# The first mixer: the convolution's gates at the inner norm's statistics, rotation by pairs of heads, and later convolution products between attention steps

## What was changed

The weight plan moves the convolution's input and output gate: the first half of a_u comes after a_gc, and the second half and all of a_gb (48 tiles) after the values. TensorE sums the squares of both inner norms between the two halves of a_gc, in two banks; VectorE does both norms in one run of eight steps. The rotation product of a pair of heads is issued one query group after that pair's queries, and its rotation has a buffer of its own (a_rope). The 48 late tiles are laid between the attention steps, six in each of the first eight; VectorE convolves the second half and applies both output gates in steps 3 to 8. The mixer's output goes to a_c_high and a_c_low in place of h_high and h_low, which the late products still read; so the output projection is written out here with the same order of products. The core of the diff:

```diff
...
-    feature_major(("a_u",), "a_w_in", 0, spans(2 * CONV_W, 4), n_rows=D, per=2)
-    feature_major(("a_gb",), "a_w_in", 0, spans(0, 4), n_rows=D, per=2)
+    def pair_of(name, first, g):
+        feature_major((name, g), "a_w_in", 0, spans(first + 2 * P * g, 2), n_rows=D, together=True)
+    pair_of("a_u", 2 * CONV_W, 0)
...
+    pair_of("a_u", 2 * CONV_W, 1)
+    pair_of("a_gb", 0, 0)
+    pair_of("a_gb", 0, 1)
...
+A_WOVEN, A_WOVEN_TO = 6, 8
...
+        act.activation(t.sq[:, 0:6, 0:SEQ], t.a_qn[:, :, :], ACT.Square).then_inc(s.inner_squared, 1)
+        act.wait_ge(*sig.emptied("a_ckv", 0))
+        act.activation(t.sq[:, 6:8, 0:SEQ], t.a_kvn[:, :, :], ACT.Square).then_inc(s.inner_squared, 1)
         weights.behind("a_ckv", 0)
         weights.behind("a_kr", 0)
-        weights.behind("a_gc", 1)
-
-        def inner_norm(i, src, k0, n_t, width):
-            act.activation(t.sq[:, 0:n_t, 0:SEQ], src[:, :, :], ACT.Square).then_inc(s.inner_squared, 1)
-            act.wait_ge(s.inner_summed, i + 1)
-            root(bank(6)[:, 0:SEQ], width, t.mT[:, 3, 0:SEQ], t.mT[:, 4, 0:SEQ]).then_inc(s.inner_root, 1)
-            for k in range(k0, k0 + n_t):
-                act.wait_ge(s.inner_scaled, k + 1)
-                act.copy(t.a_c_high[:, k, :], src[:, k - k0, :]).then_inc(s.inner_rounded, 1)
-        for i in range(3):
-            act.wait_ge(*sig.emptied("a_cq", i))
-        inner_norm(0, t.a_qn, 0, 6, Q_RANK)
-        weights.behind("a_u", 1)
-        act.wait_ge(*sig.emptied("a_ckv", 0))
-        inner_norm(1, t.a_kvn, 6, 2, KV_RANK)
-        weights.behind("a_gb", 1)
+        weights.behind("a_gc", 0)
+        act.wait_ge(s.inner_summed, 2)
+        for i, width in enumerate((Q_RANK, KV_RANK)):
+            root(bank(6 + i)[:, 0:SEQ], width, t.mT[:, 3 + i, 0:SEQ], t.mT[:, 5 + i, 0:SEQ]).then_inc(s.inner_root, 1)
...
+        def between(i):
+            if 1 <= i <= A_WOVEN_TO:
+                weights.beyond(("a_v",), A_WOVEN * i)
+            if i in (7, 9):
+                act.wait_ge(*sig.emptied("a_gb", (i - 7) // 2))
+                for k in (i - 7, i - 6):
+                    act.copy(t.a_c_high[:, k, :], t.a_yc[:, k, :]).then_inc(s.y_rounded, 1)
 
         def head_out(u):
             if u % 2:
                 act.wait_ge(s.unit_weighed, u + 1)
-                act.copy(t.h_high[:, 4 + u // 2, X1], bank(4 + u // 2 % 2)[:, 0:SEQ]).then_inc(s.y_rounded, 1)
-        causal_units(0, A_UNITS, t.a_units, head_out)
+                act.copy(t.a_c_high[:, 4 + u // 2, :], bank(4 + u // 2 % 2)[:, 0:SEQ]).then_inc(s.y_rounded, 1)
+        causal_units(0, A_UNITS, t.a_units, head_out, between)
...
+        for k in range(KD):
+            gain = gains[0][:, k:k + 1] if k < 6 else gains[1][:, k - 6:k - 5]
+            dve.scalar_tensor_tensor(inner(k), inner(k), gain, t.mT[:, 3 if k < 6 else 4, 0:SEQ], ALU.mult, ALU.mult).then_inc(s.inner_scaled, 1)
+            if k:
+                inner_low(k - 1)
+            if k == 5:
+                gate_in(1)
+                weights.behind("a_gc", 1)
...
+        queries(0)
+        weights.behind("a_q", 0)
+        convolve(0, (0, 1))
+        convolve(1, (0, 1))
+        weights.behind("a_q", 1)
+        rope(0)
+        queries(2)
+        weights.behind("a_q", 2)
+        rope(1)
+        weights.behind("a_q", 3)
+        rope(2)
+        keys(0)
+        weights.behind("a_k", 0)
+        rope(3)
+        keys(1)
+        weights.behind("a_k", 1)
+        convolve(2, (0, 1))
         weights.behind("a_v")
-        for k in range(4):
-            y_low(k + 1, k, X1, t.a_yc[:, k, :])
+
+        def between(i):
+            if 1 <= i <= A_WOVEN_TO:
+                weights.beyond(("a_v",), A_WOVEN * i)
+            if i == 3:
+                conv_in(1)
+            if i in (4, 5, 6):
+                convolve(i - 4, (2, 3))
+            if i == 6:
+                gate_out(0)
+            if i == 8:
+                gate_out(1)
...
-        project("a_gc", 4, hk, SEQ)
-
-        def inner_stats(i, n_t):
+
+        def gate_in(g):
+            wait_free("a_gc", g)
+            for i in range(2):
+                product(bank(sig.banks.bank["a_gc", g])[:, SEQ * i:SEQ * i + SEQ], hk, ("a_gc", g) if i else ())
+        gate_in(0)
+        for i, first, n_t in ((0, 0, 6), (1, 6, 2)):
             pe.wait_ge(s.inner_squared, i + 1)
             for k in range(n_t):
-                ins = matmul(bank(6)[:, 0:SEQ], t.ones[:, :], t.sq[:, k, 0:SEQ], k == 0, k == n_t - 1)
+                ins = matmul(bank(6 + i)[:, 0:SEQ], t.ones[:, :], t.sq[:, first + k, 0:SEQ], k == 0, k == n_t - 1)
             ins.then_inc(s.inner_summed, 1)
-        inner_stats(0, 6)
-        project("a_u", 4, hk, SEQ)
-        pe.wait_ge(s.inner_scaled, 1)
-        inner_stats(1, 2)
-        project("a_gb", 4, hk, SEQ)
+        gate_in(1)
...
+        def conv_part(name, g, k, i):
+
+            if (k, i) == (0, 0):
+                wait_free(name, g)
+            ins = multiply(bank(sig.banks.bank[name, g])[:, SEQ * i:SEQ * i + SEQ], w.take(), hk[k], (k, i) == (0, 0), k == KD - 1)
+            w.finished(ins, *((name, g) if (k, i) == (KD - 1, 1) else ()))
+        for k in range(KD):
+            conv_part("a_u", 0, k, 0)
+            conv_part("a_u", 0, k, 1)
         inner = [(t.a_c_high[:, k, :], t.a_c_low[:, k, :]) for k in range(KD)]
         pe.wait_ge(s.inner_low, 6)
-        project("a_q", 8, inner[0:6], SEQ)
-        wait_emptied("a_q", 4)
-        for pair in range(4):
+
+        def queries(g):
+            wait_free("a_q", g)
+            for i in range(2):
+                product(bank(sig.banks.bank["a_q", g])[:, SEQ * i:SEQ * i + SEQ], inner[0:6], ("a_q", g) if i else ())
+
+        def swap(pair):
             wait_free("a_rope", pair)
+            pe.wait_ge(*sig.emptied("a_q", pair))
             pe.matmul(bank(sig.banks.bank["a_rope", pair]), t.const("rope_swap")[0:MLA_QD, :],
                       t.a_qT[0:MLA_QD, 2 * pair:2 * pair + 2, :].rearrange("p h t -> p (h t)"),
                       start=True, stop=True).then_inc(s.rot_turned, 1)
+
+        def keys(g):
+            wait_free("a_k", g)
+            for i in range(2):
+                product(bank(sig.banks.bank["a_k", g])[:, SEQ * i:SEQ * i + SEQ], inner[6:8], ("a_k", g) if i else ())
+        queries(0)
+        queries(1)
+        swap(0)
+        queries(2)
+        swap(1)
+        queries(3)
+        swap(2)
         pe.wait_ge(s.inner_low, 8)
-        project("a_k", 4, inner[6:8], SEQ)
+        keys(0)
+        swap(3)
+        keys(1)
...
+        woven = [(name, g, k, i) for name, g in (("a_u", 1), ("a_gb", 0), ("a_gb", 1)) for k in range(KD) for i in range(2)]
+
+        def between(i):
+            for part in woven[A_WOVEN * i:A_WOVEN * i + A_WOVEN]:
+                conv_part(*part)
...
```

More of the change, by code:

```diff
@@ L416, in evacuation_plan, with at @@
     e = Evacuations()
-    e.stage(range(6), of("a_cq", 3, dve) + of("a_ckv", 1, dve) + of("a_kr", 1, dve)
-            + of("a_gc", 2, dve) + of("a_u", 2, dve) + of("a_gb", 2, dve) + of("a_swap", 1, dve)
-            + of("a_q", 4, ["dve", "act"]) + of("a_rope", 4, dve) + of("a_k", 2, dve) + of("a_v", 2, act))
+    def at(name, i, by, b):
+        return (name, i), by, b
+    e.stage((), [at("a_cq", i, "dve", i) for i in range(3)]
+            + [at("a_ckv", 0, "dve", 3), at("a_kr", 0, "dve", 4), at("a_gc", 0, "dve", 5), at("a_gc", 1, "dve", 0),
+               at("a_swap", 0, "dve", 1), at("a_u", 0, "dve", 2),
+               at("a_q", 0, "dve", 3), at("a_q", 1, "act", 4), at("a_rope", 0, "dve", 0), at("a_q", 2, "dve", 5), at("a_rope", 1, "dve", 1),
+               at("a_q", 3, "act", 7), at("a_rope", 2, "dve", 2), at("a_k", 0, "dve", 4), at("a_rope", 3, "dve", 3), at("a_k", 1, "dve", 5),
+               at("a_v", 0, "act", 6), at("a_v", 1, "act", 7), at("a_u", 1, "dve", 6), at("a_gb", 0, "dve", 7), at("a_gb", 1, "dve", 6)])
     e.stage((2, 0, 4, 5, 3, 1), of("c_z", 2, dve) + of("c_k", 2, dve) + of("c_v", 2, act)
@@ L860, in mixer_a @@
         weights.behind("a_cq")
+        for i in range(3):
+            act.wait_ge(*sig.emptied("a_cq", i))
+        act.activation(t.sq[:, 0:6, 0:SEQ], t.a_qn[:, :, :], ACT.Square).then_inc(s.inner_squared, 1)
+        act.wait_ge(*sig.emptied("a_ckv", 0))
+        act.activation(t.sq[:, 6:8, 0:SEQ], t.a_kvn[:, :, :], ACT.Square).then_inc(s.inner_squared, 1)
         weights.behind("a_ckv", 0)
         weights.behind("a_kr", 0)
[L863 to L878 removed]
+        weights.behind("a_gc", 0)
[3 more added lines that the diff above has]
+        for k in range(KD):
+            if k == 4:
+                weights.behind("a_gc", 1)
+            src = t.a_qn[:, k, :] if k < 6 else t.a_kvn[:, k - 6, :]
+            act.wait_ge(s.inner_scaled, k + 1)
+            act.copy(t.a_c_high[:, k, :], src).then_inc(s.inner_rounded, 1)
         act.wait_ge(s.a_k_roped, 1)
@@ L881, in mixer_a @@
```

(116 more changed lines are left out.)

10 lines of the change are left out of this document (5 added, 5 removed).

## The computation

```python
def mixer_a(xn, w_in, conv_w, q_norm, w_q_up, kv_norm, w_kv_up, w_out):
    b, s, _ = xn.shape
    proj = xn @ w_in
    ...
    g_b, g_c, hv, c_q, c_kv, k_r = jnp.split(proj, [o1, o2, o3, o4, o5], axis=-1)
    y_conv = g_b * short_conv(g_c * hv, conv_w)
    pos = jnp.arange(s)
    q = (rms_norm(c_q, q_norm) @ w_q_up).reshape(b, s, MLA_HEADS, MLA_NOPE + MLA_ROPE)
    q = jnp.concatenate([q[..., :MLA_NOPE], rope(q[..., MLA_NOPE:], pos)], axis=-1)
    kv = (rms_norm(c_kv, kv_norm) @ w_kv_up).reshape(b, s, MLA_HEADS, MLA_NOPE + MLA_V)
    k_rope = jnp.broadcast_to(rope(k_r[:, :, None, :], pos), (b, s, MLA_HEADS, MLA_ROPE))
    k = jnp.concatenate([kv[..., :MLA_NOPE], k_rope], axis=-1)
    v = kv[..., MLA_NOPE:]
    y_mla = dense_causal_attention(q, k, v).reshape(b, s, MLA_HEADS * MLA_V)
    return jnp.concatenate([y_conv, y_mla], axis=-1) @ w_out
```

## Baseline

| | before |
|---|---|
| median of 3 runs | 1181.28 us (1178.7 to 1183.87) |
| the profiled execution's own time | 1181.27 us |
| its span | 1180.0 us |
| TensorE matmul (PE) busy | 1095.3 us, 93% |
| VectorE (DVE) busy | 721.7 us, 61% |
| ScalarE (ACT) busy | 534.1 us, 45% |
| granted TensorE clock, mean | 0.953 |
| one low-part split of eight tiles on VectorE (L1238) | 1223 ns |

### Profiler output for the unedited kernel

One profiled execution on the slowest core, in us unless ns is written; L12 is line 12 of the kernel. 1 busy time (PEld: TensorE's weight loads), 2 busy tenths in 40 slices (PEclk: granted clock), 3 DMA queues, 4 the chain that ended last, 5 costly groups with the idle time before them and its releaser, 6 DMA issues.

```text
span 1180.0 us, 18943 instructions
## 1 busy us (share of the span) xinstructions
PE 1095.3 (93%) x7878; PEld 1009.0 (86%) x7878; DVE 721.7 (61%) x1332; ACT 534.1 (45%) x918; POOL 19.5 (2%) x28
## 2 busy tenths in 40 slices
PE   7999789999998889999899999899999899998886
PEld 7898489999998787778799999899878669797876
DVE  4677657655557657775765555677737635645443
ACT  4443544544445234564454444444325534235542
POOL 0010000000002000000000000000000010000000
PEclk8999899999999988999999999999989979899888
DMA  8425142655552331112454555333332214222101
GB/s 332 179 72 179 36 143 72 219 209 180 181 212 74 141 144 41 68 37 98 161 210 179 184 186 192 118 128 124 130 107 103 77 42 173 107 107 99 69 13 36
DMA packets 22900, 152.27 MB, mean 129 GB/s; under 512 B 2360, under 2 KB 4552, under 8 KB 5152
## 3 DMA queue, kind: packets, MB, share of 16 engines
q1 hardware_dynamic: 20784, 144.71, 34.5%
q10 hardware_dynamic: 1632, 4.64, 1.1%
q0 software_dynamic: 400, 1.72, 0.4%
HBM read 150.00 MB, written 1.07 MB: 128 GB/s over the span
## 4 chain that ended last, share of the span: by engine, by line
PE 79%; DVE 12%; ACT 6%; issue 3%; DMA 1%; ACTq 0%; DVEq 0%
PE psum L2161 69%; DVE weights_low L1238 3%; ACT weights_high L712 2%; PE psum L2325 1%; PE psum L2324 1%; PE psum L2433 1%; PE psum L2335 1%; DMA params<-params_dram 1%; PE psum L2579 1%; PE psum L2581 1%; PE psum L2607 0%; DVE c_k L1338 0%; ACT d_prob L1048 0%; PE psum L2468 0%; DVE c_blocks L1554 0%
## 5 line engine op out<-in xcount | busy, mean ns | idle before, releaser
L1238 DVE TENSOR_TENSOR weights_low<-weight_ring,weights_high 128x1024 fp32r<-128x1024 f32 x273 | 330.4, 1223 | 230.5 <-ACT weights_high L712 228.0
L2161 PE MATMUL psum<-operand_high,weights_high 128*128 128x256 f32 (+1 forms) x1304 | 390.9, 300 | 30.2 <-DVE weights_low L1238 11.4
L712 ACT CAST weights_high<-weight_ring 128x1024 fp32r<-128x1024 f32 x273 | 282.8, 1046 | 256.8 <-PE psum L2161 235.6
L2161 PE MATMUL psum<-operand_high,weights_low 128*128 128x256 f32 (+1 forms) x1304 | 375.0, 288 | 0.0
L2161 PE MATMUL psum<-operand_low,weights_high 128*128 128x256 f32 (+1 forms) x1304 | 375.0, 288 | 0.0
L2161 PEld LDWEIGHTS psum<-operand_high,weights_high 128*128 128x128 f32 x1304 | 253.7, 195 | 36.2 <-issue 15.3
L2161 PEld LDWEIGHTS psum<-operand_low,weights_high 128*128 128x128 f32 x1304 | 252.9, 194 | 2.1
L2161 PEld LDWEIGHTS psum<-operand_high,weights_low 128*128 128x128 f32 x1304 | 253.2, 194 | 0.0
L2161 PE MATMUL psum<-hidden_high,weights_high 128*128 128x256 f32 x512 | 144.0, 281 | 0.0
L2161 PE MATMUL psum<-hidden_low,weights_high 128*128 128x256 f32 x512 | 143.1, 280 | 0.0
L2161 PE MATMUL psum<-hidden_high,weights_low 128*128 128x256 f32 x512 | 143.1, 279 | 0.0
(11 more groups left out here) (370 smaller groups left out, 1501.4 us busy)
## 6 DMA issues: line engine op xcount, KB each, us to landing
weight_ring<-weights_dram SPq DMA_DIRECT2D x137, 1024.0 KB, 4.9
constants<-constants_dram ACTq DMA_DIRECT2D x1, 2152.0 KB, 8.1
d_bias<-by_distance_dram POOLq DMA_DIRECT2D x1, 1664.0 KB, 7.6
residual<-x_t_dram ACTq DMA_DIRECT2D x2, 512.0 KB, 7.4
out_t<-squares SPq DMA_DIRECT2D x2, 512.0 KB, 3.1
constants<-constants_dram ACTq DMA_DIRECT2D x1, 945.0 KB, 9.5
params<-params_dram ACTq DMA_DIRECT2D x1, 347.0 KB, 8.3
identity<-constants_dram ACTq DMA_DIRECT2D x1, 64.0 KB, 7.9
```

What stands on the lines that cost most here:

```text
L712: nc.scalar.copy(t.w_high[:, n % SPLITS, :], raw).then_inc(s.weights_rounded, 1)
L1238: nc.vector.tensor_tensor(t.w_low[:, n % SPLITS, :], raw, t.w_high[:, n % SPLITS, :].bitcast(F32), ALU.subtract).then_inc(s.weights_split, 1)
L2161: return pe.matmul(out, lhs, rhs, start=start, stop=stop, skip_group_check=True)
```

## Measured

New time over old: 0.9869, so faster.

The kernel with the change takes 1165.6 us, median of 4 runs (1161.64 to 1166.78), against 1179.99 us for the kernel before in the same session: 14.4 us less, a ratio of 0.9869 (95% interval 0.9843 to 0.9895). The prediction was 1171.5 us, range 1164 to 1179.

What follows compares the result with a forecast made beforehand. TensorE was taken to set the pace where the change acts. 10 us gained, 0 to 3 more from attention's clock, 1 to 3 lost to VectorE: about 10 us less than 1181.3, so 1171.5 us, range 1164 to 1179.

Steps and rivals of the forecast that it cites:

- The statistics and the rotation: Before attention: TensorE's waits of 4.4 and 1.9 us plus about 2 us of half clock behind each; about 10 us go.
- the step that failed: Attention with 48 late convolution tiles woven in: 38 us against 21.6 + 17.0 = 38.6 us, so little gained.
- the eight woven steps: In attention: eight steps, each 2.1 us of products and about 1.9 us of the unit, some 32 us.
- the four last: Attention's last four steps, with nothing woven in: another 6 us.
- The clock in attention: Part of attention ran at clock 0.50; 0 to 3 us more gained from the clock there.
- VectorE's cost: VectorE nearly full from the statistics to the last key copy, and near full in attention: 1 to 3 us lost.
- The danger named for the other side: In attention: late VectorE makes TensorE wait about 2 us in most of twelve steps, at half clock; near 1190 us.

## Afterwards

### Why the prediction's direction was right and its size short

**What made the kernel faster.** TensorE is kept supplied through the first mixer. Measured over the mixer's stage, from the root of its pre-norm to the root of its post-norm, the time falls from 140.0 to 122.7 us, 17.3 us. With the gates laid at both norms' statistics alone (rotation and weave undone) the stage is 130.7 us: 9.3 us, the largest part, 1173.25 us for the kernel against 1180.93. With the rotation by pairs added it is 127.4 us: 3.3 us. With the late convolution products woven into attention as well, 122.7 us: 4.7 us. In the other order the weave takes 5.6 us (130.7 to 125.05) and the rotation 2.4, so the last two overlap by about 1 us. In whole time the gains are 7.7 us (statistics alone), 10.1 (with the rotation), 10.3 (with the weave instead) and 14.4 us (all three): the order is that of the stage, and each is 1.6 to 4.7 us less than there.

**The statistics and the rotation: right in kind, 2 us short.** The prediction added the waits for the squares (4.4 us) and the last query copy (1.9 us) to about 2 us of half clock behind each, about 10 us. From the pre-norm's root to the first scores the kernel before took 89.0 us, the kernel with the statistics alone 80.6 us and with the rotation by pairs as well 76.8 us: 8.4 and 3.8 us, together 12.2. The weave takes 1.6 us of that back (below), so the kernel after, at 61.4 us with 17.0 us of products moved out, is 10.6 us shorter there. The split by part and by kind:

- The statistics' 9.3 us in the whole stage hold the 4.4 us of waits, 0.9 us from the output projection, which no longer waits for the last row's split before its first product, and 4.0 us more, of which two half-clock stretches of 3.4 us behind the waits account for up to 3.4. The granted clock was 0.50 right behind both waits. Filling the kernel before's three waits with useless products kept the clock at 1.00 there and shortened the stage by 4.2 us, so in the mixer a lost clock has a price of its own: 3.3 us of it before the first scores, where the third stretch's share went into a longer wait for VectorE, and 0.9 us in attention. In whole time that kernel was no faster (ratio 0.9989; the interval, 0.997 to 1.0009, leaves out the 0.9964 that 4.2 us would make). In its one profile start-up and the later stages were 4.4 us longer, and over all its runs the mean granted clock rose by 0.001 where 10.2 us less of half clock would have raised it by 0.0043. So most of the half clock came back in other stages; why it did stays open.
- The rotation gives its wait plus its half-clock stretch (1.9 and 1.7 us by the trace before) at its own place, 3.8 us without the weave and 3.9 with it, but with the weave only 2.4 us of that stay in the stage. With the rotation alone undone, the half-clock stretch sat in the rotation (85.8 to 89.2 us); with it in pairs a stretch of the same length sits at the start of the woven attention (94.2 to 97.6 us), whose first step takes 4.3 us instead of 2.9. So 1.5 us of what was saved at one place was paid at the other.

The Trainium skill, "TensorE: Matmul & The Clock Gate", section "What's actually happening", says that the throttled clock is the default and that activity releases it. The traces agree in this: the clock stayed at 1.00 in all three places once dummy products filled the waits.

**The weave: the step that failed.** The prediction gave it 38 us against 21.6 + 17.0 = 38.6 us, so "little is gained there". Both numbers were off, the first by a small part, the second by a reading error:

- Attention before was not 21.6 us. The row at 142.59 us was taken for the last of attention, but it was only the last in a stretch that had been cut at 143 us. Behind it came two more turned blocks and value products (143.39 and 143.86 us), and the first output product began at 146.28. From first scores to there it was 25.25 us, so the price before was 42.3 us, not 38.6.
- After the change attention takes 35.3 us, not 38: with the steps filled, TensorE is busy for 28.0 of 28.4 us. The prediction added TensorE's share of a unit, 1.9 us, to 2.1 us of woven products, about 4 us per step, which is what the trace shows (scores at 107.45, 111.44, 115.55 and 119.65 us). But the second to fourth steps have no unit to weigh yet and take 2.8 to 3.1 us from scores to scores (98.77, 101.56, 104.34, 107.45). The first, at half clock, takes 4.3 us (94.43 to 98.77). So the eight woven steps take 29.3 us in place of 32 (to 123.75 us), and the four last 6.0 us, as priced.

Attention thus gives 6.9 us, of which the projection's earlier start explains 0.9 at most; against the kernel with the weave alone undone (24.7 us) it is 6.3 us.

**The clock in attention: priced at 0 to 3 us, by itself worth 0.7.** The kernel before had 10.2 us at half clock there. With the weave undone and dummy products in attention's idle time the half clock was gone altogether, yet attention took 24.0 us against 24.7 and the stage 126.6 against 127.4. VectorE bounds the first half of an unwoven attention (busy 10.5 of 10.7 us), so TensorE's clock hardly matters, and TensorE has room for other work: 17.0 us of late products lengthen attention by 10.7 us (24.7 to 35.3). The clock alone does not give the weave's gain; the work laid in has to be useful. Once it is laid in, TensorE sets the pace and its clock counts: the 3.4 us at half clock at the start of the woven attention cost 1.5 us. How much of the 6.3 us would be left with the woven steps at half clock no run shows. The Trainium skill, "Perfetto Trace Analysis", section "Optimization Strategies", puts the aim as keeping the matmul engine as highly utilized as possible. The two runs show that the useful part of this is what counts here: against the same unwoven kernel, utilization by dummies gave 0.7 us of the stage, by late products 4.7.

**VectorE's cost: right in kind.** One to 3 us were set aside for it. With 48 tiles fewer between the inner norms and the queries, the queries wait 1.2 us for VectorE's sixth split of a normed row (a_c_low), which VectorE does behind half of the gate and two weight splits, and the time before attention is 1.6 us longer than with the weave undone, the 17.0 us of moved products set against it. The danger named for the other side, VectorE late in most steps and half clock with it, did not come: it was busy for 24.3 of 28.4 us in the woven steps, and only the first 3.4 us of attention ran at half clock.

**The sum.** 10.6 us before the first scores and 6.8 from there to the post-norm's root make 17.3 before rounding; 2.4 us of that do not show in the span because start-up and the later stages, with the same programs, were longer in the profile after. The forecast of about 10 us less (1171.5 us) lay 4 us short of the measured 14.4 us because the weave's 6 to 7 us in attention were missing from it; without the 2.4 to 2.9 us that the later stages and start-up took, the gap would have been wider.

### What to carry to other kernels

When a stage's end is read from a timeline, look for the first instruction of the next stage; the last row of a stretch of time need not be the last of the stage. A product stream laid into a loop in which another engine sets the pace costs less there than where it stood alone (here 10.7 us instead of 17.0), and it takes cover from its old place: check what then waits there (here 1.2 us for the normed rows). Ask of a lost clock which engine sets the pace: 10.2 us of half clock behind three waits were worth some 4 us of the stage, 3.4 us at the start of the woven attention 1.5 us, and 10.2 us in an attention that VectorE paced 0.7 us. And look at the whole time too: the 4 us behind the waits did not show in it.

### What the runs showed of the hardware

The same 2.3 us idle time ahead of the first scores was followed by a half-clock stretch in one kernel (94.2 to 97.6 us, woven, rotation by pairs) and by full clock in another (97.6 to 101.0 us, woven, rotation undone), so a wait alone does not tell whether the clock falls behind it. The stretches of the mixer lasted from 3.4 to 10.2 us, and start-up held 6.8 us of half clock in one profile (the kernel before) and 10.2 in another (the kernel after). Of the fourteen runs of the kernel before, the slowest took 1184.28 us at a mean granted clock of 0.950 and the fastest 1175.86 us at 0.958. That spread is as wide as one part of this change, which is why the parts are compared by the stage.

Half clock taken out at one place can stand at another: with three waits filled the mixer had 10.2 us less of it, but the run's mean granted clock rose by 0.001 (0.9541 to 0.9551), where that alone would make 0.0043. With an unwoven attention's idle time filled the mixer had the same 10.2 us less, the mean granted clock rose from 0.955 to 0.959, and the time stayed.
